# The first layer of a four-layer network in another order on every engine

### What is the reference?

```python
def _mixer_rglru_swa(h, cos, sin, w_in, conv_w, conv_b, w_a, b_a, w_i, b_i, lam,
                     q_gain, k_gain, sinks, w_out):
    B, T, _ = h.shape
    x_rnn, gate, q, k, v = jnp.split(h @ w_in, SPLIT_AB, axis=-1)
    y_rnn = jax.nn.gelu(gate) * _rg_lru(x_rnn, conv_w, conv_b, w_a, b_a, w_i, b_i, lam)
    q = _rotary(_rmsnorm(q.reshape(B, T, ATT_HEADS, ATT_HEAD_DIM), q_gain), cos, sin)
    k = _rotary(_rmsnorm(k.reshape(B, T, ATT_KV_HEADS, ATT_HEAD_DIM), k_gain), cos, sin)
    v = v.reshape(B, T, ATT_KV_HEADS, ATT_HEAD_DIM)
    y_att = _swa_with_sinks(q, k, v, sinks)
    return jnp.concatenate([y_rnn, y_att], axis=-1) @ w_out
...
    for layer in range(DEPTH):
        j = layer // 2
        if layer % 2 == 0:
            h = h + _mixer_rglru_swa(_rmsnorm(h, mix_norm_ab[j]), att_cos, att_sin, ab_w_in[j],
                                     lru_conv_w[j], lru_conv_b[j], lru_w_a[j], lru_b_a[j],
                                     lru_w_i[j], lru_b_i[j], lru_lambda[j], q_norm[j], k_norm[j],
                                     attn_sinks[j], ab_w_out[j])
...
        h = h + _swiglu(_rmsnorm(h, ffn_norm[layer]), ffn_w_gu[layer], ffn_w_down[layer])
```

### What does the change do?

The first weight chunk is fetched and split in two halves, and TensorE starts on the first four blocks of rows when the first half is split. ScalarE forms the squares of the tokens ahead of the first chunk and no longer behind it, TensorE does eight instead of four matmuls on zeros ahead of the token transposes, and the transpose of the gain vectors comes after all of the tokens'. The second head group's scores go to PSUM banks 0 to 3, those of the input projection's chunks, in place of 2, 3, 6 and 7. Within the mixer the lists of TensorE, VectorE and ScalarE are put in another order: the query swap comes ahead of the key factors, the split of chunk 5 behind the key and query rotation, half a chunk stands between dependent steps, and the second group's scores come ahead of the first group's `attend`. The square of the second queries moves from ScalarE to GpSimd, and VectorE first copies those queries out of PSUM. The output projection does banks 6, 7, 4, 5 ahead of the second group's end, and its last two chunks column by column for banks 0 to 3.

Lines that are the same as before, helpers of one line and the names of the semaphores are cut.

```diff
@@ sp_in0 @@
+    elif k == 0:
+        sp.dma_start(dst[:, 0:4, :], in0_cols(k)[:, 0:4, :]).then_inc(raw_in[n0 % SLOTS], 16)
+        sp.dma_start(dst[:, 4:8, :], in0_cols(k)[:, 4:8, :]).then_inc(S["raw_h"], 16)
     else:
@@ act_start @@
+    def first_hi(half, landed, done):
+        act.wait_ge(landed, 16)
+        c = slice(1024 * half, 1024 * half + 1024)
+        act.activation(w_hi[:, 0, c], raw[:, 0, c], ACT.Copy).then_inc(S[done], 1)
     link = chain(act, "chain_act")
-    act.wait_ge(S["gains"], 1)
-    for kt in range(4):
-        fill_hi(kt)
-    split_hi(0, 0)
-    for kt in range(4, KT):
-        fill_hi(kt)
-    split_hi(1, 0)
     act.wait_ge(S["memd"], 2)
+    act.wait_ge(S["in_x"], 64)
...
+    first_hi(0, raw_in[0], "w_h0")
+    act.wait_ge(S["gains"], 1)
+    for kt in range(KT):
+        fill_hi(kt)
+    first_hi(1, S["raw_h"], "w_hi")
+    split_hi(1, 0)
@@ pe_start @@
     pe.wait_ge(S["memd"], 1)
-    for _ in range(4):
+    for _ in range(8):
...
-        if kt == 4:
-            pe.wait_ge(S["in_va"], 16 * (len(va_rows) + 4))
-            pe.transpose(ps[:, 7 * 512:7 * 512 + NA], va[0:NA, :], ident[0:NA, 0:NA]).then_inc(S["vecT"], 1)
-        elif kt == 7:
-            pe.wait_ge(S["gains"], 1)
...
+    pe.wait_ge(S["in_va"], 16 * (len(va_rows) + 4))
+    pe.transpose(ps[:, 7 * 512 + 288:7 * 512 + 288 + NA], va[0:NA, :], ident[0:NA, 0:NA]).then_inc(S["vecT"], 1)
@@ dve_start @@
-    for kt in range(4):
+    def first_lo(half, name, done):
+        dve.wait_ge(S[name], 1)
+        c = slice(1024 * half, 1024 * half + 1024)
+        dve.tensor_tensor(w_lo[:, 0, c], raw[:, 0, c], w_hi[:, 0, c].bitcast(F32), ALU.subtract).then_inc(S[done], 1)
+    for kt in range(KT - 1):
         token_tile(kt)
     dve.wait_ge(S["vecT"], 1)
-    dve.tensor_copy(gcol[:, 0:NA], ps[:, 7 * 512:7 * 512 + NA]).then_inc(S["gains"], 1)
-    for kt in range(4, KT):
-        token_tile(kt)
+    dve.tensor_copy(gcol[:, 0:NA], ps[:, 7 * 512 + 288:7 * 512 + 288 + NA]).then_inc(S["gains"], 1)
+    token_tile(KT - 1)
     dve.wait_ge(S["gains"], 1)
...
-    split_lo(0, 0)
+    first_lo(0, "w_h0", "w_l0")
     for kt in range(KT):
         dve_fill(0, kt, G_MIX0, 0, T1)
+    first_lo(1, "w_hi", "w_lo")
     split_lo(1, 0)
...
-GROUP_BANKS = ((4, 5, 6, 7), (2, 3, 6, 7))
+GROUP_BANKS = ((4, 5, 6, 7), (0, 1, 2, 3))
@@ pe_l0 @@
-    pe_narrow(pe, base, 0, 0, T1, ("xl", 0))
+    for kt in range(KT):
+        if kt in (0, 4):
+            pe.wait_ge(S["w_lo" if kt else "w_l0"], 1)
+        pe.wait_ge(S["xl"], max(kt + 1, 2))
+        for m in range(2):
+            last = product(pe, m, 0, kt * 256 + m * P, xn_hi[:, kt * T1:(kt + 1) * T1], xn_lo[:, kt * T1:(kt + 1) * T1],
+                           T1, kt == 0, kt == KT - 1)
+    last.then_inc(S["pe_chunk"], 1)
     pe.wait_ge(S["in_vb"], 16 * len(vb_rows))
...
     half(4, 0)
+    pe.wait_ge(S["ea"], 2)
+    pe.wait_ge(S["vn0"], 1)
+    pe.wait_ge(S["kd0"], 1)
+    swap((Q0T, Q0T + 1), 4).then_inc(S["perm0"], 1)
+    pe.wait_ge(S["hrs"], 1)
+    squares(0, 2, 6 * 512, True)
+    half(4, 1)
     pe.wait_ge(S["kd0"], 2)
...
     ins.then_inc(S["hb0"], 1)
-    pe.wait_ge(S["ea"], 2)
-    pe.wait_ge(S["vn0"], 1)
-    pe.wait_ge(S["kd0"], 1)
-    swap((Q0T, Q0T + 1), 4).then_inc(S["perm0"], 1)
-    squares(0, 2, 6 * 512, True)
-    half(4, 1)
+    half(5, 0)
     pe.wait_ge(S["ropeq0"], 1)
...
     scores(0)
-    half(5, 0)
     half(5, 1)
...
     half(6, 0)
-    turn_p(0)
+    pe.wait_ge(S["ed"], 6)
+    swap((Q0T + 2, Q0T + 3), 2).then_inc(S["perm0"], 1)
     pe.wait_ge(S["ea"], 3)
-    pe.wait_ge(S["ed"], 5)
-    swap((Q0T + 2, Q0T + 3), 2).then_inc(S["perm0"], 1)
     squares(2, 4, 3 * 512 + 288, False)
     half(6, 1)
+    turn_p(0)
+    pe.wait_ge(S["ropeq0"], 2)
+    pe.wait_ge(S["ed"], 7)
+    scores(1)
     attend(0)
-    pe.wait_ge(S["ropeq0"], 2)
-    pe.wait_ge(S["hrs"], 3)
-    scores(1)
...
-    out(0, (0, 1, 4, 5))
-    out(1, (0, 1, 4, 5))
+    out(0, (6, 7, 4, 5))
+    out(1, (6, 7, 4, 5))
+    out(2, (6, 7))
     turn_p(1)
-    out(2, (0, 1, 4, 5))
+    out(2, (4, 5))
     attend(1)
-    out(0, (6, 7, 2, 3)).then_inc(S["pe_chunk"], 1)
-    out(1, (6, 7, 2, 3)).then_inc(S["pe_chunk"], 1)
-    out(2, (6, 7, 2, 3)).then_inc(S["pe_chunk"], 1)
-    out(3, range(8)).then_inc(S["pe_chunk"], 1)
+    out(0, (2, 3, 0, 1)).then_inc(S["pe_chunk"], 1)
+    out(1, (2, 3, 0, 1)).then_inc(S["pe_chunk"], 1)
+    for m in range(4):
+        last = out(2, (m,))
+        if m == 3:
+            last.then_inc(S["pe_chunk"], 1)
+        out(3, (m,))
+    out(3, (4, 5, 6, 7)).then_inc(S["pe_chunk"], 1)
@@ dve_l0 @@
                                      lamc[:, 2 * l + n:2 * l + n + 1]).then_inc(S["lamd"], 1)
-    split_lo(base + 5, 0)
...
+    rope_q(0)
+    split_lo(base + 5, 0)
     dve.wait_ge(S["hb0"], 1)
...
-    rope_q(0)
-    split_lo(base + 6, 0)
     chunk_out(4, y0[:, 0:2, :])
     factors(2, 0, 4)
-    maxima(0)
+    split_lo(base + 6, 0)
     dve.wait_ge(S["lru_t"], 1)
     dve.scalar_tensor_tensor(out=lt[:, :, :], in0=la2, scalar=1.0, in1=lt[:, :, :], op0=ALU.add, op1=ALU.mult).then_inc(S["lru_m"], 1)
+    maxima(0)
     dve.wait_ge(S["pe_chunk"], base + 6)
-    dve.tensor_scalar(y0[:, Q0T + 2:Q0T + 4, :], bank(2, 2)[:, :, 0:T1], qg8, None, ALU.mult).then_inc(S["ed"], 1)
-    split_lo(out0, 0)
-    normalise(0)
-    rope_q(1)
+    dve.tensor_copy(rsw[:, :, :], bank(2, 2)[:, :, 0:T1]).then_inc(S["ed"], 1)
+    dve.wait_ge(S["ed"], 5)
+    dve.tensor_scalar(y0[:, Q0T + 2:Q0T + 4, :], rsw[:, :, :], qg8, None, ALU.mult).then_inc(S["ed"], 1)
     dve.wait_ge(S["lru_m"], 2)
...
-    turned(0)
+    split_lo(out0, 0)
     for kt in range(4):
...
     link(ins)
-    split_lo(out0 + 1, 0)
+    normalise(0)
     chunk_out(6, y0[:, 2:4, :])
+    rope_q(1)
     factors(3, 4, 8)
-    heads_lo(0)
     dve.wait_ge(S["gelu"], 1)
     dve.tensor_tensor(lt[:, :, :], xc[:, :, :], y0[:, 0:4, :], ALU.mult).then_inc(S["scan"], 1)
-    maxima(1)
+    turned(0)
     dve.wait_ge(S["yrnh"], 1)
...
+    maxima(1)
+    split_lo(out0 + 1, 0)
+    heads_lo(0)
     split_lo(out0 + 2, 0)
@@ act_l0 @@
     split_hi(base + 5, 0)
+    heads_std(2, 0, 2, 6 * 512)
+    split_hi(base + 6, 0)
     act.wait_ge(S["lamd"], 4)
...
-    heads_std(2, 0, 2, 6 * 512)
-    split_hi(base + 6, 0)
     split_hi(out0, 0)
-    exponentials(0)
-    act.wait_ge(S["ed"], 5)
-    act.activation(n0sq[:, 2:4, :], bank(2, 2)[:, :, 0:T1], ACT.Square).then_inc(S["ea"], 1)
     act.wait_ge(S["lru_m"], 1)
     act.activation(lt[:, :, :], lt[:, :, :], ACT.Sqrt, scale=-1.0).then_inc(S["lru_m"], 1)
+    exponentials(0)
     heads_std(3, 2, 4, 3 * 512 + 288)
+    split_hi(out0 + 1, 0)
+    act.wait_ge(S["ed"], 7)
+    act.activation(y0[:, 0:4, :], y0[:, 0:4, :], ACT.Gelu_apprx_tanh).then_inc(S["gelu"], 1)
     turned_meta(0)
-    split_hi(out0 + 1, 0)
-    heads_hi(0)
-    act.wait_ge(S["ed"], 6)
-    act.activation(y0[:, 0:4, :], y0[:, 0:4, :], ACT.Gelu_apprx_tanh).then_inc(S["gelu"], 1)
-    split_hi(out0 + 2, 0)
     act.wait_ge(S["scan"], 1)
     act.activation(tiles(xn_hi[:, 0:4 * T1], T1), lt[:, :, :], ACT.Copy).then_inc(S["yrnh"], 1)
+    split_hi(out0 + 2, 0)
+    heads_hi(0)
     exponentials(1)
@@ pool_l0 @@
     for n, (src, t0, t1, i0) in enumerate((("ea", KRT, KRT + 1, 4), ("ea", Q0T, Q0T + 2, 0), ("ed", Q0T + 2, Q0T + 4, 2))):
-        pool.wait_ge(S[src], (1, 2, 5)[n])
+        if n == 2:
+            pool.wait_ge(S["ed"], 5)
+            pool.tensor_tensor(n0sq[:, 2:4, :], rsw[:, :, :], rsw[:, :, :], ALU.mult).then_inc(S["ea"], 1)
+        pool.wait_ge(S[src], (1, 2, 6)[n])
...
```

More of the change, by code:

```diff
@@ L249, in sem @@
             S[name] = es.enter_context(nc.semaphore(name))
-        for name in """in_x in_va in_vb memd xsd dgr rbc rcp0 ed ea hrs kd0 ropeq0 ptd pta yrnh raw_q raw_r lru_s in_cst in_lru in_ret out_dram raw0 raw1 raw2 raw3 w_hi w_lo pe_chunk pe_tile h_ready stat std rstd
+        for name in """in_x in_va in_vb memd xsd dgr rbc rcp0 ed ea hrs kd0 ropeq0 ptd pta yrnh raw_q raw_r raw_h w_h0 w_l0 lru_s in_cst in_lru in_ret out_dram raw0 raw1 raw2 raw3 w_hi w_lo pe_chunk pe_tile h_ready stat std rstd
             xh xl g1 silu silur act ah al evac hsq hacc
@@ L1052, in group_view @@
         def group_view(g):
-            if g == 0:
-                return bank(4, 4).rearrange("p (r b) c -> p r b c", b=2)
-            return ps[:, :].rearrange("p (h r b c) -> p h r b c", h=2, r=2, b=2)[:, :, 1]
+            return bank(GROUP_BANKS[g][0], 4).rearrange("p (r b) c -> p r b c", b=2)
         def slots4(x, g):
@@ L1237, in out @@
                 for m in ms:
[L1238 to L1244, removed]
+                    if k == 0 and m in (0, 4):
+                        pe.wait_ge(S["xcat_l"], 2 - m // 4)
                     o = ps[:, m * 512:m * 512 + T1]
@@ L1328, in turned @@
                 dve.wait_ge(S["pta"], g + 1)
-                for r in range(2):
```

(3 more changed lines are left out.)

### Where does the old version spend its time?

How to read it: one execution, slowest core, us unless ns; L and a number is a source line. 1 busy time by engine, 2 the same in 40 slices (tenths; PEclk the granted TensorE clock), 3 DMA queues, 4 the chain that set the end, 5 groups by cost and what they waited for, 6 DMA issues and landing times.

```text
span 2137.8 us, 27911 instructions
## 1 busy us (share of the span) xinstructions
PE 2066.9 (97%) x11878; PEld 1798.2 (84%) x11878; DVE 1169.3 (55%) x1102; ACT 997.4 (47%) x1074; POOL 281.7 (13%) x193
## 2 busy tenths in 40 slices
PE   7789999999999999999999989999999999999998
PEld 6679999998999998887877878887887787777886
DVE  5455445654454545455555865545554556676453
ACT  5544434334354335435445645445444535646443
POOL 3103421304234300001200001001000210001000
PEclk8889999999999999999999999999999999999999
DMA  7224556532455555555543436555555553345553
GB/s 192 71 87 159 176 177 207 170 127 99 138 177 170 170 174 195 180 189 165 179 156 117 139 137 205 188 178 170 183 181 187 168 177 126 107 164 169 179 182 113
DMA packets 195137, 343.64 MB, mean 161 GB/s; under 512 B 14058, under 2 KB 97292, under 8 KB 194908
## 3 DMA queue, kind: packets, MB, share of 16 engines
q1 hardware_dynamic: 194388, 339.73, 48.2%
q0 software_dynamic: 368, 0.79, 0.2%
q10 hardware_dynamic: 280, 1.66, 0.2%
HBM read 341.10 MB, written 1.05 MB: 160 GB/s over the span
## 4 chain that ended last, share of the span: by engine, by line
PE 82%; DVE 7%; ACT 6%; DMA 3%; issue 1%; POOL 0%; SPq 0%; DVEq 0%; POOLq 0%
PE banks L472 15%; PE banks L475 15%; PE banks L473 15%; PE banks L316 9%; PE banks L318 9%; PE banks L317 9%; PE banks L367 3%; DVE w_lo L309 2%; ACT w_hi L302 2%; PE banks L1547 2%; DMA raw<-w_in 1%; ACT e L2227 1%; PE banks L511 1%; DMA raw<-ffn_wg 1%; DVE hT L715 1%
## 5 line engine op out<-in xcount | busy, mean ns | idle before, releaser
L309 DVE TENSOR_TENSOR w_lo<-raw,w_hi 128x2048 fp32r<-128x2048 f32 x321 | 750.8, 2340 | 605.0 <-ACT w_hi L302 604.8
L302 ACT ACTIVATE w_hi<-raw 128x2048 fp32r<-128x2048 f32 x321 | 613.6, 1913 | 688.9 <-DMA raw<-ffn_wd 150.7
L472 PE MATMUL banks<-w_hi,xn_hi 128*128 128x512 f32 x1248 | 494.1, 396 | 11.0 <-DVE w_lo L309 10.6
L473 PE MATMUL banks<-w_lo,xn_hi 128*128 128x512 f32 x1248 | 487.9, 391 | 0.0
L475 PE MATMUL banks<-w_hi,xn_lo 128*128 128x512 f32 x1248 | 482.8, 391 | 0.0
L316 PE MATMUL banks<-xn_hi,w_hi 128*128 128x272 f32 x1104 | 323.9, 293 | 7.4 <-DVE xn_lo L423 7.4
L318 PE MATMUL banks<-xn_hi,w_lo 128*128 128x272 f32 x1104 | 320.8, 291 | 0.0
L317 PE MATMUL banks<-xn_lo,w_hi 128*128 128x272 f32 x1104 | 319.4, 289 | 0.0
L472 PEld LDWEIGHTS banks<-w_hi,xn_hi 128*128 128x128 f32 x1248 | 235.5, 189 | 62.4 <-DVE w_lo L309 14.2
L475 PEld LDWEIGHTS banks<-w_hi,xn_lo 128*128 128x128 f32 x1248 | 235.4, 189 | 50.0
L473 PEld LDWEIGHTS banks<-w_lo,xn_hi 128*128 128x128 f32 x1248 | 235.6, 189 | 46.7
(11 more groups left out here) (333 smaller groups left out, 2505.1 us busy)
## 6 DMA issues: line engine op xcount, KB each, us to landing
raw<-w_in SPq DMA_DIRECT2D x60, 1024.0 KB, 5.2
raw<-ffn_w_gu SPq DMA_DIRECT2D x44, 1024.0 KB, 5.1
raw<-ffn_wd SPq DMA_DIRECT2D x44, 1024.0 KB, 4.8
raw<-ffn_wg SPq DMA_DIRECT2D x40, 1024.0 KB, 5.1
raw<-ffn_wu SPq DMA_DIRECT2D x40, 1024.0 KB, 5.0
raw<-ret_w_in SPq DMA_DIRECT2D x24, 1024.0 KB, 5.1
raw<-ffn_w_down SPq DMA_DIRECT2D x22, 1024.0 KB, 4.9
raw<-ret_w_out SPq DMA_DIRECT2D x8, 1024.0 KB, 4.9
```

Source lines behind the costliest of these rows:

```text
L302: nc.scalar.activation(w_hi[:, n0 % SLOTS, :], raw[:, n0 % SLOTS, :], ACT.Copy).then_inc(S["w_hi"], 1)
L309: nc.vector.tensor_tensor(w_lo[:, n0 % SLOTS, :], raw[:, n0 % SLOTS, :], w_hi[:, n0 % SLOTS, :].bitcast(F32), ALU.subtract).then_inc(S["w_ ...
L472: pe.matmul(ps[:, (b + n) * 512:(b + n + 1) * 512], xh, h, start=start, stop=False)
L473: pe.matmul(ps[:, (b + n) * 512:(b + n + 1) * 512], xh, o, start=False, stop=False)
```

### How long did it take before?

| what | before |
|---|---|
| time, median of 3 runs | 2140.26 us (2138.7 to 2140.29) |
| profiled execution | 2139.68 us, span 2137.8 us |
| TensorE busy | 2066.9 us, 97% of the span |
| VectorE busy | 1169.3 us, 55% |
| ScalarE busy | 997.4 us, 47% |
| mean granted TensorE clock | 0.985 of full speed |
| chain that ended last, by engine | PE 82%, DVE 7%, ACT 6%, DMA 3% |

### What was expected?

In the first layer's mixer the chain between the engines bounds, elsewhere TensorE. Waits of 21.1 us and 8.9 us of clock make about 30 us; new waits take back 11, leaving 19 us less: 2121 us, range 2112 to 2131.

### Did it help?

Run time went down by 0.99%.

| what | before | after |
|---|---|---|
| median time | 2140.28 us (2138.7 to 2140.78, 4 runs) | 2118.92 us (2118.73 to 2119.29, 4 runs) |
| span of the profiled execution | 2137.8 us | 2116.9 us |
| mean granted TensorE clock | 0.985 | 0.993 |
| first product of the stage behind the mixer starts at | 155.69 us | 134.40 us |

The ratio is 0.9901, 95% interval 0.9888 to 0.9913: 21.4 us less. The whole of it lies in the start and the first layer's mixer, since the first product behind the mixer starts 21.3 us earlier and the rest of the span is as long as it was (1982.1 us before, 1982.5 us after).

A forecast was written before the change was run, and what follows sets the result against it.

The forecast's parts named there:

- The clock is a price of its own: Behind three waits in the first layer's mixer, 8.8, 5.0 and 4.0 us of matmuls run at 1.2 GHz; 8.9 us to win.
- The longest gap: Ahead of the key factors: query swap and half chunk fill the 5.4 us wait; full clock behind it gives 4.4 us more.
- The start: First chunk's products: half a first chunk lets them begin earlier, 3.5 of the first 5.4 us.
- the wait at the first transposes: First transposes in the mixer: the half chunk and swap now ahead of them take most of the 3.6 us wait.
- the scans: VectorE does four scans ahead of the normalisation: a new wait of 1 to 2 us, with some cold clock behind.
- GpSimd's square: Slow square on GpSimd in the mixer: a new wait of 1 to 2 us, with some cold clock behind.
- The output projection's wait for the first heads' low part: Low part in banks 4 and 5: a new wait of 1 to 2 us, with some cold clock behind.
- the wait for the second group's weights: Second group's exponentials now follow the output projection's wait: a new wait of 1 to 2 us, some cold clock behind.
- the 30 us: Whole gain to be won in the first layer's mixer: 21.1 us of waits and 8.9 us of clock, about 30 us.
- The 4.2 us ahead of it: TensorE's wait of 4.2 us, to be covered by the recurrence's product ready earlier and banks 6 and 7 free.

### Why was the prediction right?

The prediction was 2121 us, 19 us less than before; the kernel took 2118.92 us, 21.4 us less. The main cause is as it was put: the first layer's mixer is bound by the chain between the engines, the new order closes gaps of TensorE, and a gap costs its length and then the clock. In the two traces the first product starts 3.55 us earlier, TensorE waits 9.07 us less behind it, and works 8.67 us less on the same matmuls, 21.3 us together.

**The clock is a price of its own.** The prediction counted 17.8 us of half-speed work behind three waits, 8.9 us of it to be won. With the order before and only matmuls on zeros in TensorE's five gaps, the granted clock stayed at 1.00 behind those three, the mixer ended 9.6 us earlier, and the time was 6.8 us less by the medians (interval 5.6 to 11.6). The Trainium skill says on the page "TensorE: Matmul & The Clock Gate", section "What's actually happening": "the default state is throttled, and activity releases the throttle." The traces agree: 0.50 over 8.8 us behind the 5.4 us gap, 1.00 there when the gap held matmuls. Not every gap cost clock: in the kernel after it stayed at 1.00 behind a wait of 1.30 us, and also behind the 1.88 us ahead of the next stage, where in the kernel before, behind 1.96 us, it was 0.60 for 4.3 us.

**The longest gap.** The prediction took the query swap and a half chunk ahead of the key factors to be worth the 5.4 us wait and 4.4 us of clock, 9.8 us. That part alone, with half of chunk 5 ahead of the scores and the matching moves on VectorE and ScalarE, put on the kernel before, brought the end of the first half of chunk 6 10.4 us forward; 3.2 us of it were given back further on in the same mixer, and the time was 8.0 us less (interval 5.6 to 11.6).

**The start.** The prediction said 3.5 us, and the first product came 3.55 us earlier. The first chunk's end came only 2.7 us earlier (27.46 for 30.19 us), as more of it ran at the low clock. Added to the kernel with the key and query part, the new start made the time 3.3 us shorter. The eight matmuls on zeros did not keep the clock for what follows: it was 1.00 up to 9.5 us but 0.55 between 10 and 20 us, and the token tiles still followed one another every 0.83 us, as before.

**The step that missed: the wait at the first transposes.** The prediction said that a half chunk and the swap ahead of the transposes would take most of the 3.6 us, and gave the scans 1 to 2 us. The wait was 3.9 us in the kernel after, since VectorE, when the exponentials had ended at 76.8 us, first finished the split of a chunk, at 78.3 us, and then ran its four scans (2.56 us) ahead of the normalisation, and the transposes behind it ran at 0.57 of full clock. With the normalisation ahead of the scans the wait was 1.31 us and the transposes 2.6 us shorter; the kernel then won 26.0 us on the one before, and not 21.4. So the scans in that place cost some 5 us, where 1 to 2 us and a part of the cold clock were given. The prediction also left out that the second queries' copy and scaling, there so that GpSimd can square them, took VectorE 2.2 us (71.45 to 73.65 us), in the kernel before one step of 0.78 us, and that the split behind them took 3.31 us and not 2.29 while GpSimd was at work. Both stand ahead of the normalisation too and may explain the 1.31 us that were left; no run tried that.

**The terms that were too large.** GpSimd's square was to cost 1 to 2 us. It took 1.09 us, ended at 73.35 us, and TensorE's swap ahead of its use began only at 74.28: no wait for the square itself. The output projection's wait for the first heads' low part was 1.30 us, the wait for the second group's weights 0.90 us and the one ahead of that group's product with the values 0.65 us, all within or under the 1 to 2 us given. Of the 30 us, 8.7 were not won, where 11 were predicted: 3.9 us at the first transposes, 2.9 us in these three waits, and 1.9 us of the start, as the 30 held its wait of 5.4 us in full though only 3.5 of it were to be won. One term was too small and others too large, and they offset each other: that the sum is off by only 2 us is luck in part.

**What the output projection won.** The 4.2 us ahead of it became 1.30. The profile names no engine for the 4.2 us, but TensorE began at 119.23 us, when VectorE had just ended the low part of the recurrence's product, in the kernel before:

```profile
117.85 1.28 DVE L1403 TENSOR_TENSOR xn_lo<-lru_t,xn_hi 128x1088 fp32r<-128x1088 f32 x1
```

In the kernel after the same step ended at 93.99 us, ahead of the output projection's first product at 97.28: that the recurrence's product would be ready earlier came true. The projection's end won nothing: from the end of the second group's product with the values to the first product behind the mixer it is 17.3 us before (138.38 to 155.69) and 17.2 after (117.17 to 134.40), with its last chunks column by column. In both the split of the next stage's second chunk ends just ahead of the residual sum, at 154.1 and 132.8 us.

Left open: the second group's banks were not tried apart from its order. Its scores now come ahead of the first group's product with the values, while the banks 6 and 7 of before still hold the first group's transposes, so that order needs other banks. The two, with the output projection's order and the moves on VectorE, ScalarE and GpSimd that go with them, make up some 10 us of the 21 (21.4 us less the 11.3 us that the start and the key and query part won on the kernel before).

### What carries over to other kernels?

Where an engine that bounds the kernel stands still for another, count the wait and then read the granted clock of the stretch behind it: here the new order took away 9.07 us of waits and 8.67 us of slow work with them. Fill the gap with work that is due in any case; matmuls on zeros in the gaps won 6.8 us (interval 5.6 to 11.6) without moving anything, which is also a cheap way to measure the clock's share. When you reorder, ask of each engine what now stands between a result that came in and the operation TensorE waits for: four scans of 2.6 us in all, put in such a place, cost some 5 us.

### What did the runs show of the hardware?

A VectorE operation can be lengthened by one of GpSimd. The low part of a chunk takes 2.29 us as a rule, but 3.31 us in the kernel after at 75.04 us, while GpSimd's product ran from 73.73 to 76.20 us:

```profile
72.26 1.09 POOL L1549 TENSOR_TENSOR n0sq<-rsw 128x544 f32<-128x544 f32 x1 [16.29 <-DVE rsw L1397]
73.73 2.47 POOL L1551 TENSOR_TENSOR rt<-y,cst 128x544 f32<-128x544 f32 x1 [0.38 <-DVE y L1399]
```

The same product took 1.36 us for the first queries, with VectorE idle through it. At 73.73 us it took 2.47 us, while a product of VectorE, begun just ahead of it, ran to 75.00 us:

```profile
73.71 1.29 DVE L1403 TENSOR_TENSOR lru_t<-lru_t,lru_i 128x1088 f32<-128x1088 f32 x1
```

In the kernel before, the second queries' product began at 85.56 us, behind the start of a VectorE split at 85.40, and it was GpSimd's that took long, 3.31 us. The Trainium skill, on the page "SBUF — State Buffer", section "Who interferes with whom", says that the two engines share one port pair as an exclusive lock, and that the order of issue decides which of them is blocked. The trace agrees nearly: by an estimate from these rows, 75.04 to 76.20 us blocked and 2.29 us of work would be 3.45 us, measured 3.31. No run took this overlap away.
